# Conformer input chunks transposed by VectorE instead of TensorE, with the input, the sums of squares and the layer norm rescheduled

## The chip, the cores and the metric

One core of a Trainium2 chip runs the whole program. The metric is device microseconds of one execution. There are three runs of the kernel before and one execution with the profiler, and the times below name which of them they are. TensorE, VectorE (DVE in the rows), ScalarE (ACT), GpSimd (POOL) and SyncE (SP) each run their own instruction list in order and meet at semaphores.

## What is computed

One layer of a streaming encoder with 256 tokens and a model width of 2048, in float32. The part that matters here is its beginning:

```python
h = rms_norm(x, norm_mix)
c_q, c_kv, k_rope, u_in, gate_a, gate_b = split(h @ w_in)
y_a = mla_branch(...)                      # 16 heads, chunk-causal
# y_b: conformer convolution branch
a, g = split(u_in + b_conv_in, 2)          # 1024 channels each
u = a * sigmoid(g)
u = causal_depthwise_conv(u, w_dw, 31 taps) + b_dw
y_b = silu(layer_norm(u)) @ w_pw2 + b_pw2
x = x + (sigmoid(gate_a) * y_a + sigmoid(gate_b) * y_b) @ w_o
x = x + cross_attention(rms_norm(x), rms_norm(mem))   # 4 heads, 256 memory tokens
x = x + swiglu(rms_norm(x))
return rms_norm(x, norm_final)
```

## The kernel before, in words

**Tiles and passes.** Every product with a weight matrix is cut into chunks of 512 columns and these into tiles of two 128-row blocks. A tile passes through a ring of four slots: SyncE loads it into `raw`, ScalarE rounds it into `w_hi` (`split_hi`), VectorE subtracts to get `w_lo` (`split_lo`), and TensorE does three products for each block and each half of the tokens (lo x hi, hi x lo, hi x hi; lines 357 to 359), twelve to a tile. A slot is filled again once the tile four before it is done, so `split_hi` and `split_lo` for tile t + 4 stand at step t in each engine's list. The list of each engine is written out by hand: the same loops over chunks and t = 0 to 7 stand in all of them, and other work is put at a chosen t.

**The accumulator.** A chunk gathers in two PSUM banks, `acc[:, 0]` and `acc[:, 1]`, for the two halves of the tokens. There is no second pair: the first product of the next chunk into a bank waits for `acc_free[b]`, which ScalarE gives after copying the bank to `stage` (or elsewhere) at its t = 7, ahead of the split of that step.

**The start.** The first tile is cut in two halves so that the products can start early (`head_products`); TensorE runs `keep_busy(17)`, 17 products of the identity, before it. `x` comes in pieces (`x_piece`) between the first weight tiles on SyncE's queue, ScalarE and VectorE make the operand `mixT` from it two blocks at a time (`operand_hi`, `operand_lo`), and ScalarE also squares it into `sqT`. VectorE folds the 16 rows of squares to four (`fold_squares`, three adds of 128x1024), and TensorE sums over the partitions with eight one-column products against `ones` (`add_squares`, line 418; the trace has two records for each). The mean gives the factor that scales every later eviction. `fold_squares(1, ...)` and `add_squares(1)` do the same for the memory tokens, which GpSimd loads over `xs` during the conformer chunks: TensorE's part stands after tile 7 of conformer chunk 3, VectorE's at t = 3 and t = 5 of that chunk.

**The conformer input.** Four chunks c = 0 to 3 hold the two halves of `a` and of `g` in the order a0, g0, a1, g1. Each is evicted to `stage` token by channel and has to be turned to channel by token. TensorE does that with `turn_stage` (eight transposes of 128x128 into PSUM, line 369) at t = 1 of the next chunk. VectorE then adds the bias to the a half out of PSUM (`glu_input`, line 1350), ScalarE takes tanh of the g half (`sigmoid_turned`, line 884; c = 2, t = 2 for g0), and VectorE multiplies (`glu`, line 1359). The turned result, `uT`, feeds 31 taps of the convolution, which VectorE spreads over the attention pairs (20 taps, `taps`) and the first four memory chunks (11 taps, `late_taps`). In the fifth memory chunk (T_E + 32) the layer norm is done across TensorE, VectorE and ScalarE.

**The pairs and the memory chunks.** Eight pairs of heads follow (`gate_and_pair`), each with a gate chunk of eight tiles, q (2 tiles) and kv (2). In the last one, at t = 8 to 11, ScalarE and VectorE make the memory operands 0 to 3 into `mixT`, and 4 to 7 at t = 0 to 3 of the first memory chunk; TensorE waits for operand t before tile t there (`op_lo`). That chunk also holds the attention of the last pair.

Of the kernel before, what the change touches and what calls it, by code (L numbers as in the profile page):

```python
# [28 lines left out]
P = 128  # L29
# [35 lines left out]
Q_CQ, Q_CKV, Q_B, Q_C, Q_LAST = 0, 1, 2, 6, 13  # L65
Q_K, Q_D, Q_F, Q_G, Q_H = 14, 18, 22, 23, 27
# [20 lines left out]
def program(nc, x, xT, memT, positions, vecs, w_in, w_uq, w_ukv, w_dwT, w_pw2, b_pw2, w_o, w_q_mem, w_kv_mem,  # L87
# [10 lines left out]
    with ctx:  # L98
# [124 lines left out]
        g_ready = sem("g_ready")  # L223
# [46 lines left out]
        def _(sp):  # L270
# [67 lines left out]
        def _(pe):  # L338
# [114 lines left out]
            for c in range(4):  # L453
                for t in range(8):
# [7 lines left out]
                    if t == 1 and c > 0:  # L462
                        turn_stage(Q_B + c - 1, 2 * (S_B + c))
# [57 lines left out]
            def gate_and_pair(i, first, last=False):  # L521
                for t in range(8):
                    products(i * 12 + T_C, t, 8, mixT, 2 * t, 2, CH, i * 3 + C_C)
                    if first and t == 1:
                        turn_stage(Q_B + 3, 2 * (S_B + 4))
# [64 lines left out]
            for t in range(8):  # L590
                products(T_E + 32, t, 8, mixT, 2 * t, 2, CH, C_E + 4)
                if t == 1:
                    turn_stage(Q_K + 3, 2 * (S_K + 4))
                if t == 1:
# [18 lines left out]
            with pe.Fori(5, 8) as c:  # L613
# [149 lines left out]
        def _(act):  # L763
# [64 lines left out]

            act.wait_ge(x_head, 16)
            operand_hi(0, "norm_mix")  # L830
            act.wait_ge(raw_head, 16)
            fn(w_hi[:, 0, 0:CH], raw[:, 0, 0:CH], ACT.Copy).then_inc(hi_head, 1)
# [6 lines left out]
            for t in range(8):  # L839
                if t < 6:  # L840
                    if t % 2 == 0:
                        act.wait_ge(x_in[t // 2 + 1], 16)
                    operand_hi(t + 2, "norm_mix")
                if t == 7:
# [9 lines left out]
                for g in ((0, 1), (2, 3), (4,), (5,), (6, 7), (), (), ())[t]:  # L854
                    squares(g)
# [87 lines left out]
            def gate_and_pair(i, first, last=False):  # L943
                for t in range(12):
# [27 lines left out]
                    if first and t == 2:  # L972
                        act.wait_ge(g_ready, 1)
                        sigmoid_turned(1, Q_B + 3)
# [4 lines left out]
                    if last and t >= 8:  # L979
                        operand_hi(t - 8, "norm_mem")  # L980
# [31 lines left out]
            for t in range(8):  # L1012
                if t == 7:
                    act.wait_ge(r_ready, R_MEM + 1)
                    to_stage(C_E, T_E + 8, 2 * S_K, 2 * (Q_B + 4), R_MEM)
# [4 lines left out]
                if t < 4:  # L1020
                    operand_hi(t + 4, "norm_mem")
# [11 lines left out]
            for t in range(8):  # L1033
# [3 lines left out]
                if t == 1:  # L1037
                    keys_out(3, Q_K + 3)
                if t == 3:
# [13 lines left out]
            with act.Fori(5, 8) as c:  # L1053
# [185 lines left out]
        def _(dve):  # L1239
# [56 lines left out]
            def fold_squares(n, part):  # L1296
# [4 lines left out]
                else:  # L1301
                    dve.wait_ge(sq_done, 8 * n + 8)
                    V.tensor_tensor(sqT[:, 8:12, :], sqT[:, 8:12, :], sqT[:, 12:16, :], ALU.add).then_inc(sums_step, 1)
                sums[0] += 1
                if part == 1:
                    dve.wait_ge(sums_step, sums[0])
                    V.tensor_tensor(sqT[:, 0:4, :], sqT[:, 0:4, :], sqT[:, 8:12, :], ALU.add).then_inc(sq_added, 1)
# [14 lines left out]
            for t in range(16):  # L1322
# [4 lines left out]
                if t == 2 or t == 5:  # L1327
                    fold_squares(0, t // 4)
# [16 lines left out]
            def glu_input(c, q):  # L1345
                for g in range(2):
                    dve.wait_ge(turned, 2 * q + g + 1)
                    for k in range(2):
                        j = 4 * c + 2 * g + k
                        ins = V.tensor_scalar(uT[:, j, TAPS - 1:], tp[:, g, k * TOK:(k + 1) * TOK],  # L1350
                                              vcol("b_conv_in", j), None, ALU.add)
                    ins.then_inc(turned_out[g], 1)

            def glu(c, q):
# [599 lines left out]
```

## Time and profile before

| what | value |
|---|---|
| runs, median (lowest to highest of 3) | 1681.59 us (1680.79 to 1682.99) |
| the profiled execution, its own time | 1683.29 us |
| its span, first to last instruction | 1681.1 us |
| mean granted TensorE clock | 0.997 of full |
| TensorE busy | 1659.8 us, 99% |
| VectorE busy | 1111.0 us, 66% |
| ScalarE busy | 826.2 us, 49% |
| GpSimd busy | 102.0 us, 6% |

The page gives, for one profiled execution, the busy time of the engines, then the span in slices, the DMA queues, the chain of work that ended last, and the costliest groups of instructions. PE stands for the products of TensorE; a row of the timeline has the start, the duration, the engine, the line, the operation, and what ended the idle time before it in brackets. Products are pipelined, so two rows in sequence overlap; the distance of their starts is what one costs. The granted clock is a share of 2.4 GHz: 1.00 is 2.4 GHz, 0.50 is 1.2 GHz.

### The profile page before, as it was taken

To read this page: it belongs to the slowest core of one execution; us is meant where nothing else is said; L and a number is where in the kernel's file an instruction comes from. 1 tells how busy PE (TensorE), PEld (TensorE's weight loads), DVE (VectorE), ACT (ScalarE), POOL (GpSimd) and SP (SyncE) were. 2 spreads that over 40 slices of the span, in tenths; PEclk is the share of its full clock that TensorE was granted. 3 is DMA by queue.
4 is the path that set the end of the run, shared out by engine and by line. 5 is a ranking of instruction groups with operands and counts; after the bars stand their busy time and mean duration, and the time that the engine had idled before them with its cause. 6 is when DMAs were issued, how large, how long until landed. Compare 5 with 4: busy or idle time off the path is not lost.

```text
span 1681.1 us, 23696 instructions
## 1 busy us (share of the span) xinstructions
PE 1659.8 (99%) x7728; PEld 1381.2 (82%) x7728; DVE 1111.0 (66%) x1414; ACT 826.2 (49%) x1049; POOL 102.0 (6%) x152
## 2 busy tenths in 40 slices
PE   8999999999999999999999999999999999999998
PEld 6888888888888888878888788888888888888886
DVE  5546777768987457885558856666666666654453
ACT  6555565555645444555544644444444444344343
POOL 3100010001000000120001200000000000000000
PEclk9999999999999999999999999999999999999999
DMA  6865555555665655554435566666666666565563
GB/s 209 260 200 163 175 157 164 153 166 159 183 212 182 197 191 175 181 192 157 150 133 174 189 196 193 191 186 187 196 200 198 190 193 193 189 223 188 176 213 136
DMA packets 160481, 309.67 MB, mean 184 GB/s; under 512 B 10256, under 2 KB 16400, under 8 KB 160176
## 3 DMA queue, kind: packets, MB, share of 16 engines
q1 hardware_dynamic: 158240, 301.50, 58.2%
q0 software_dynamic: 1488, 6.42, 1.1%
q10 hardware_dynamic: 704, 1.11, 0.2%
q8 instruction: 29, 0.48, 0.1%
q14 instruction: 20, 0.16, 0.0%
HBM read 306.89 MB, written 2.10 MB: 184 GB/s over the span
## 4 chain that ended last, share of the span: by engine, by line
PE 90%; DVE 4%; issue 3%; ACT 2%; DMA 1%; SPq 0%; DVEq 0%; ACTq 0%; POOLq 0%; POOL 0%
PE acc L357 27%; PE acc L359 27%; PE acc L358 27%; DVE w_lo L1247 2%; PE tp L369 1%; DVE x_f L1572 1%; ACT w_hi L772 1%; DMA raw<-in_w_in_dram 1%; PE acc L563 1%; PE acc L565 1%; PE sc L492 1%; PE acc L564 1%; PE ov L516 0%; PE sc L497 0%; PE acc L544 0%
## 5 line engine op out<-in xcount | busy, mean ns | idle before, releaser
L1247 DVE TENSOR_TENSOR w_lo<-raw,w_hi 128x1024 fp32r<-128x1024 f32 (+3 forms) x591 | 718.1, 1220 | 464.1 <-ACT w_hi L772 455.4
L772 ACT ACTIVATE w_hi<-raw 128x1024 fp32r<-128x1024 f32 (+3 forms) x591 | 606.0, 1027 | 764.3 <-PE acc L359 727.7
L357 PE MATMUL acc<-w_hi,crossT 128*128 128x512 f32 x832 | 325.1, 391 | 0.9 <-DVEq L1590 0.8
L358 PE MATMUL acc<-w_lo,crossT 128*128 128x512 f32 x832 | 323.9, 389 | 0.0
L359 PE MATMUL acc<-w_hi,crossT 128*128 128x512 f32 x832 | 323.9, 389 | 0.0
L357 PE MATMUL acc<-w_hi,mixT 128*128 128x512 f32 x796 | 316.4, 397 | 4.5 <-DVE w_lo L1247 2.2
L359 PE MATMUL acc<-w_hi,mixT 128*128 128x512 f32 x796 | 311.2, 391 | 0.0
L358 PE MATMUL acc<-w_lo,mixT 128*128 128x512 f32 x796 | 310.7, 390 | 0.0
L357 PEld LDWEIGHTS acc<-w_hi,crossT 128*128 128x128 f32 x832 | 156.2, 188 | 34.8 <-issue 1.6
L357 PEld LDWEIGHTS acc<-w_hi,mixT 128*128 128x128 f32 x796 | 150.0, 188 | 40.5 <-issue 6.9
L359 PEld LDWEIGHTS acc<-w_hi,crossT 128*128 128x128 f32 x832 | 156.2, 188 | 32.8
L358 PEld LDWEIGHTS acc<-w_lo,crossT 128*128 128x128 f32 x832 | 156.2, 188 | 31.9
L359 PEld LDWEIGHTS acc<-w_hi,mixT 128*128 128x128 f32 x796 | 149.8, 188 | 31.8
L358 PEld LDWEIGHTS acc<-w_lo,mixT 128*128 128x128 f32 x796 | 150.1, 189 | 29.6
L1391 DVE SCALAR_TENSOR_TENSOR conv<-uT,wdwT,conv (+1 forms) x240 | 118.2, 493 | 19.5 <-DVE conv L1391 16.7
L358 PE MATMUL acc<-w_lo,actT 128*128 128x512 f32 x336 | 130.7, 389 | 0.0
L359 PE MATMUL acc<-w_hi,actT 128*128 128x512 f32 x336 | 130.7, 389 | 0.0
L357 PE MATMUL acc<-w_hi,actT 128*128 128x512 f32 x336 | 130.7, 389 | 0.0
L1699 DVE STREAM_TRANSPOSE row_bc<-stage 32x256 f32<-32x256 f32 x176 | 76.7, 436 | 3.6
L357 PEld LDWEIGHTS acc<-w_hi,actT 128*128 128x128 f32 x336 | 63.1, 188 | 13.2
L358 PEld LDWEIGHTS acc<-w_lo,actT 128*128 128x128 f32 x336 | 63.1, 188 | 13.2
L359 PEld LDWEIGHTS acc<-w_hi,actT 128*128 128x128 f32 x336 | 63.1, 188 | 13.0
(251 smaller groups left out, 1405.1 us busy)
## 6 DMA issues: line engine op xcount, KB each, us to landing
raw<-in_w_in_dram SPq DMA_DIRECT2D x103, 512.0 KB, 3.8
raw<-in_w_gate_dram SPq DMA_DIRECT2D x88, 512.0 KB, 4.2
raw<-in_w_up_dram SPq DMA_DIRECT2D x88, 512.0 KB, 3.8
raw<-in_w_down_dram SPq DMA_DIRECT2D x80, 512.0 KB, 4.2
raw<-in_w_kv_mem_dram SPq DMA_DIRECT2D x64, 512.0 KB, 4.0
raw<-in_w_o_dram SPq DMA_DIRECT2D x32, 512.0 KB, 4.0
raw<-in_w_q_mem_dram SPq DMA_DIRECT2D x32, 512.0 KB, 3.7
raw<-in_w_o_mem_dram SPq DMA_DIRECT2D x32, 512.0 KB, 3.7
```

The lines of the kernel that those rows point to most:

```text
L357: mm(o, lo, whi, start=first and k == 0, stop=False)
L358: mm(o, hi, wlo, start=False, stop=False)
L359: ins = mm(o, hi, whi, start=False, stop=end)
L369: ins = turn(tp[:, bank, j * P:(j + 1) * P], src, ident[:, :])
L492: mm(sc[:, h, at:at + keys], qnT[:, h, qs:qs + P], knT[:, h, 0:keys], start=qs == 0, stop=False, skip_group_check=True)
L563: mm(o, lo, w_hi[:, s, k * n:(k + 1) * n], start=first and k == 0, stop=False)
L564: mm(o, hi, w_lo[:, s, k * n:(k + 1) * n], start=False, stop=False)
L565: ins = mm(o, hi, w_hi[:, s, k * n:(k + 1) * n], start=False, stop=last and k == kt - 1)
L772: fn(w_hi[:, s, 0:width], raw[:, s, 0:width], ACT.Copy).then_inc(hi_done, 1)
L1247: V.tensor_tensor(w_lo[:, s, 0:width], raw[:, s, 0:width], w_hi[:, s, 0:width].bitcast(F32), ALU.subtract).then_inc(lo_done, 1)
L1391: ins = V.scalar_tensor_tensor(out=a, in0=u, scalar=wt, in1=a, op0=ALU.mult, op1=ALU.add)
L1699: ins = V.transpose(dst[:, :, :, 32 * i:32 * i + 32], src[:, :, :, 32 * j:32 * j + 32])
```

## The change

Five things are changed. **(1)** Three of the four conformer chunks (a0, g0, a1) are no longer turned by TensorE. VectorE transposes `stage` straight into `uT` (a halves) or `conv` (g0) with 16 transposes of 32x256, three at each of t = 0 to 3 and two at t = 4 and 5 of the next chunk; at t = 6 it adds the bias in place. ScalarE takes tanh of g0 in place at c = 2, t = 6 (before: t = 2), and VectorE multiplies the first half at c = 3, t = 7 (before: c = 2, t = 3). The fourth chunk, g1, stays with TensorE. **(2)** The squares are folded to one row instead of four, with two more adds on VectorE as a third part; the sum on TensorE is two products instead of eight. For x the parts stand at t = 2, 4 and 5 (before: 2 and 5), for the memory tokens at t = 3, 5 and 6 (before: 3 and 5). **(3)** At the start ScalarE rounds the first half tile ahead of the first operand, the last piece of x is queued ahead of tile 4 instead of tile 6, and 13 products of the identity run instead of 17. **(4)** Of the memory operands, 0 and 1 are made in the last pair (t = 9 and 11) and 2 to 7 at t = 0 to 5 of the first memory chunk. **(5)** The late taps and the layer norm come one memory chunk later.

```diff
-                if t in (2, 4, 6):
-                    x_piece(2 * t, 2 * t + 4, x_in[t // 2])
+                if t == 2:
+                    x_piece(4, 8, x_in[1])
+                if t == 4:
+                    x_piece(8, 12, x_in[2])
+                    x_piece(12, 16, x_in[3])
...
-            keep_busy(17)
+            keep_busy(13)
...
                 for b in range(NB):
-                    for k in range(4):
-                        ins = mm(xt[:, b:b + 1], sqT[:, k, b * P:(b + 1) * P], ones[:, :], start=k == 0, stop=k == 3)
+                    ins = mm(xt[:, b:b + 1], sqT[:, 0, b * P:(b + 1) * P], ones[:, :], start=True, stop=True)
...
-                    if t == 1 and c > 0:
-                        turn_stage(Q_B + c - 1, 2 * (S_B + c))
...
-                for g in ((0, 1), (2, 3), (4,), (5,), (6, 7), (), (), ())[t]:
+                for g in ((0, 1), (2,), (3, 4), (5, 6), (7,), (), (), ())[t]:
                     squares(g)
...
                     if t == 7:
-                        q = Q_CKV if c == 0 else Q_B + c - 1
-                        act.wait_ge(turned, 2 * q + 2)
                         if c == 0:
+                            act.wait_ge(turned, 2 * Q_CKV + 2)
                             act.wait_ge(kr_ready, 1)
+                        else:
+                            act.wait_ge(u_turned, c)
...
-                    if c == 2 and t == 2:
+                    if c == 2 and t == 6:
                         act.wait_ge(half_r_ready, 2)
-                        sigmoid_turned(0, Q_B + 1)
+                        act.wait_ge(u_turned, 2)
+                        for k in range(4):
+                            ins = fn(conv[:, k, :], conv[:, k, :], ACT.Tanh, scale=0.5, bias=half_bg[:, k:k + 1])
+                        ins.then_inc(tanh_done, 1)
...
-                    if last and t >= 8:
-                        operand_hi(t - 8, "norm_mem")
+                    if last and t in (9, 11):
+                        operand_hi(t // 2 - 4, "norm_mem")
...
-                if t < 4:
-                    operand_hi(t + 4, "norm_mem")
+                if t < 6:
+                    operand_hi(t + 2, "norm_mem")
...
-                    V.tensor_tensor(sqT[:, 0:4, :], sqT[:, 0:4, :], sqT[:, 8:12, :], ALU.add).then_inc(sq_added, 1)
+                    V.tensor_tensor(sqT[:, 0:4, :], sqT[:, 0:4, :], sqT[:, 8:12, :], ALU.add).then_inc(sums_step, 1)
+                    sums[0] += 1
+                if part == 2:
+                    dve.wait_ge(sums_step, sums[0])
+                    V.tensor_tensor(sqT[:, 0:2, :], sqT[:, 0:2, :], sqT[:, 2:4, :], ALU.add).then_inc(sums_step, 1)
+                    sums[0] += 1
+                    dve.wait_ge(sums_step, sums[0])
+                    V.tensor_tensor(sqT[:, 0, :], sqT[:, 0, :], sqT[:, 1, :], ALU.add).then_inc(sq_added, 1)
...
+            def square_turns(t, dst):
+
+                for n in range((0, 3, 6, 9, 12, 14, 16, 16)[t], (3, 6, 9, 12, 14, 16, 16, 16)[t]):
+                    i, j = n // 4, n % 4
+                    src = stage[32 * i:32 * i + 32, :, :].rearrange("p b (k c) -> p b k c", c=P)
+                    to = dst[32 * j:32 * j + 32, :, :].rearrange("p k (b t) -> p b k t", b=NB)
+                    ins = V.transpose(to[:, :, :, 32 * i:32 * i + 32], src[:, :, :, 32 * j:32 * j + 32])
+                return ins
+
+            def u_turn(t, c):
+
+                if t == 0:
+                    dve.wait_ge(stage_full, 2 * (S_B + c + 1))
+                if t < 6:
+                    ins = square_turns(t, uT[:, 2 * c:2 * c + 4, TAPS - 1:] if c != 1 else conv[:, 0:4, :])
+                if t == 5:
+                    ins.then_inc(u_turned, 1)
+                if t == 6 and c != 1:
+                    dve.wait_ge(u_turned, c + 1)
+                    for j in range(2 * c, 2 * c + 4):
+                        ins = V.tensor_scalar(uT[:, j, TAPS - 1:], uT[:, j, TAPS - 1:], vcol("b_conv_in", j), None,
+                                              ALU.add)
+                    ins.then_inc(u_ready, 1)
...
                     split_lo(T_B + 8 * c, t + 4)
...
-                    if c == 1 and t == 2:
-                        glu_input(0, Q_B)
-                    if c == 2 and t == 3:
-                        glu(0, Q_B + 1)
-                    if c == 3 and t == 2:
-                        glu_input(1, Q_B + 2)
-                    if c == 3 and t in (3, 5):
-                        fold_squares(1, t // 4)
+                    if c > 0:
+                        u_turn(t, c - 1)
+                    if c == 3 and t == 7:
+                        glu(0)
+                    if c == 3 and t in (3, 5, 6):
+                        fold_squares(1, (0, 1, 2)[(3, 5, 6).index(t)])
```

## Rows read from the trace of the kernel before

**Rows 1.** The page's first part: busy us (share of the span) xinstructions

```profile
PE 1659.8 (99%) x7728; PEld 1381.2 (82%) x7728; DVE 1111.0 (66%) x1414; ACT 826.2 (49%) x1049; POOL 102.0 (6%) x152
```

**Rows 2.** Waits of TensorE, whole span: total us, times, longest us

```profile
PE acc L357 <- DVE w_lo L1247: 2.2, 1, 2.2
PE xt L418 <- DVE sqT L1307: 2.1, 1, 2.1
```

**Rows 3.** Timeline of TensorE: start us, us, engine, line, operation, tile, count, idle

```profile
84.32 1.03 PE L369 MATMUL tp<-ident,stage 128*128 128x128 f32 x8
85.11 0.48 PE L357 MATMUL acc<-w_hi,mixT 128*128 128x512 f32 x1
```

**Rows 4.** Groups of VectorE by shape: busy us, mean ns, idle before

```profile
L1572 DVE STREAM_TRANSPOSE x_f<-stage 32x256 f32<-32x256 f32 x96 | 41.8, 436 | 1.8
L1530 DVE TENSOR_TENSOR stage<-stage,gates 128x512 f32<-128x512 f32 x8 | 5.1, 683 | 0.0
L1627 DVE TENSOR_SCALAR probs_m<-probs_m,rowinv 128x256 f32<-128x256 f32 x8 | 2.5, 351 | 0.1
```

**Rows 5.** Timeline of TensorE at the first sum of squares

```profile
31.82 3.29 PE L418 MATMUL xt<-ones,sqT 128*128 128x1 f32 x16 [2.13 <-DVE sqT L1307]
34.97 0.77 PE L357 MATMUL acc<-w_hi,mixT 128*128 128x512 f32 x1
...
38.96 0.40 PE L357 MATMUL acc<-w_hi,mixT 128*128 128x512 f32 x1
39.66 0.31 PE L443 MATMUL acc<-w_hi,mixT 128*128 128x320 f32 x1
```

**Rows 6.** Windows at the start; after length and engines: granted clock, DMA, GB/s

```profile
12.00:16.00 4.00, 3.30 (x13) 2.47 (x14) 2.58 (x4) 3.68 (x6) 3.58 (x6) 1.00 1.04 395
24.00:28.00 4.00, 4.00 (x19) 3.31 (x19) 3.94 (x6) 4.00 (x8) 0.00 (x0) 1.00 0.41 121
...
33.00:34.00 1.00, 1.00 (x6) 1.00 (x6) 0.00 (x0) 0.00 (x0) 0.00 (x0) 0.50 0.43 49
39.00:40.00 1.00, 1.00 (x7) 0.85 (x6) 0.00 (x0) 0.47 (x3) 0.00 (x0) 1.00 0.00 0
```

**Rows 7.** Timeline of VectorE before the first sum of squares

```profile
30.53 1.23 DVE L1307 TENSOR_TENSOR sqT<-sqT 128x1024 f32<-128x1024 f32 x1
```

**Rows 8.** Timeline in chunk 2 of the conformer input: ScalarE, then TensorE

```profile
111.95 1.28 ACT L884 ACT_TABLE_LOAD   x1
...
114.69 1.07 ACT L772 ACTIVATE w_hi<-raw 128x1024 fp32r<-128x1024 f32 x1
...
123.11 0.69 ACT L897 ACTIVATE stage<-acc,rfac 128x512 f32<-128x512 f32 x1 [0.30 <-PE acc L359]
...
124.21 0.39 PE L357 MATMUL acc<-w_hi,mixT 128*128 128x512 f32 x1
```

**Rows 9.** Timeline of the last pair's end: ScalarE, VectorE, TensorE

```profile
417.94 1.06 ACT L772 ACTIVATE w_hi<-raw 128x1024 fp32r<-128x1024 f32 x1 [0.20 <-ACT q_tok L957]
418.91 0.89 ACT L822 ACTIVATE mixT<-xs,vecT 128x256 fp32r<-128x256 f32 x2
419.71 1.50 ACT L966 ACTIVATE kv_tok<-acc,rfac 128x512 f32<-128x512 f32 x2
...
420.18 1.27 DVE L1292 SCALAR_TENSOR_TENSOR mixT<-xs,vecT,mixT 128x256 fp32r<-128x256 f32 x2
...
420.56 0.47 PE L357 MATMUL acc<-w_hi,mixT 128*128 128x512 f32 x1 [0.36 <-ACTq L969]
```

**Rows 10.** Timeline around the second sum of squares: VectorE, then TensorE

```profile
142.79 1.23 DVE L1247 TENSOR_TENSOR w_lo<-raw,w_hi 128x1024 fp32r<-128x1024 f32 x1 [1.49 <-ACT w_hi L772]
...
145.19 1.22 DVE L1307 TENSOR_TENSOR sqT<-sqT 128x1024 f32<-128x1024 f32 x1
...
146.88 1.84 PE L418 MATMUL xt<-ones,sqT 128*128 128x1 f32 x16
148.58 0.49 PE L357 MATMUL acc<-w_hi,mixT 128*128 128x512 f32 x1
```

More of the change, by code:

```diff
@@ L222, in program @@
         kr_step = sem("kr_step")
-        g_ready = sem("g_ready")
+        g_ready, u_turned, u_ready, tanh_done = (sem(n) for n in ("g_ready", "u_turned", "u_ready", "tanh_done"))
         q_ready, kv_ready = sem("q_ready"), sem("kv_ready")
@@ L593, in _ @@
                     turn_stage(Q_K + 3, 2 * (S_K + 4))
+            for t in range(8):
+                products(T_E + 40, t, 8, mixT, 2 * t, 2, CH, C_E + 5)
                 if t == 1:
@@ L612, in _ @@
                         ins.then_inc(ln_back, 1)
-            with pe.Fori(5, 8) as c:
+            with pe.Fori(6, 8) as c:
                 for t in range(8):
@@ L843, in _ @@
                     operand_hi(t + 2, "norm_mix")
+                if t == 3:
+                    act.wait_ge(x_in[3], 16)
                 if t == 7:
@@ L1038, in _ @@
                     keys_out(3, Q_K + 3)
+            for t in range(8):
+                if t == 7:
+                    values_out(1, C_E + 5, T_E + 48)
+                split_hi(T_E + 40, t + 4)
                 if t == 3:
@@ L1052, in _ @@
                             .then_inc(convT_hi, 1)
-            with act.Fori(5, 8) as c:
+            with act.Fori(6, 8) as c:
                 for t in range(8):
@@ L1300, in fold_squares @@
                     V.tensor_tensor(sqT[:, 0:4, :], sqT[:, 0:4, :], sqT[:, 4:8, :], ALU.add).then_inc(sums_step, 1)
-                else:
+                    sums[0] += 1
+                if part == 1:
                     dve.wait_ge(sq_done, 8 * n + 8)
                     V.tensor_tensor(sqT[:, 8:12, :], sqT[:, 8:12, :], sqT[:, 12:16, :], ALU.add).then_inc(sums_step, 1)
-                sums[0] += 1
-                if part == 1:
+                    sums[0] += 1
                     dve.wait_ge(sums_step, sums[0])
-                    V.tensor_tensor(sqT[:, 0:4, :], sqT[:, 0:4, :], sqT[:, 8:12, :], ALU.add).then_inc(sq_added, 1)
+                    V.tensor_tensor(sqT[:, 0:4, :], sqT[:, 0:4, :], sqT[:, 8:12, :], ALU.add).then_inc(sums_step, 1)
+                    sums[0] += 1
+                if part == 2:
+                    dve.wait_ge(sums_step, sums[0])
+                    V.tensor_tensor(sqT[:, 0:2, :], sqT[:, 0:2, :], sqT[:, 2:4, :], ALU.add).then_inc(sums_step, 1)
+                    sums[0] += 1
+                    dve.wait_ge(sums_step, sums[0])
+                    V.tensor_tensor(sqT[:, 0, :], sqT[:, 0, :], sqT[:, 1, :], ALU.add).then_inc(sq_added, 1)
             def mean_of_folded(n, norm):
@@ L1326, in _ @@
                     split_lo(T_A, ahead, TW if ahead < 8 or ahead >= 16 else 2 * (COL_U - COL_KV))
-                if t == 2 or t == 5:
-                    fold_squares(0, t // 4)
+                if t in (2, 4, 5):
+                    fold_squares(0, (0, 1, 2)[(2, 4, 5).index(t)])
                 if t == 6:
@@ L1343, in _, with glu @@
                                        gain=[vcol("norm_cq", 2 * g + k) for k in range(2)])
[L1345 to L1354, printed above, removed]
-                dve.wait_ge(turned_out[0], q + 1)
-                dve.wait_ge(turned_out[1], q + 1)
+            def square_turns(t, dst):
[18 more added lines that the diff above has]
+                    ins.then_inc(u_ready, 1)
+            def glu(c):
+                dve.wait_ge(u_ready, c + 1)
+                if c == 0:
+                    dve.wait_ge(tanh_done, 1)
+                else:
+                    dve.wait_ge(turned_out[0], Q_B + 1)
+                    dve.wait_ge(turned_out[1], Q_B + 1)
                 for j in range(4 * c, 4 * c + 4):
@@ L1442, in gate_and_pair @@
                         attention(t, i - 1, i + (Q_C - 1))
-                    if last and t >= 8:
-                        operand_lo(t - 8, "norm_mem", G_MEM + t - 7)
+                    if last and t in (9, 11):
+                        operand_lo(t // 2 - 4, "norm_mem", G_MEM + t // 2 - 3)
                     at = share_first if first else share_last if last else share
@@ L1467, in _ @@
                 split_lo(T_E, t + 4)
-                if t < 4:
-                    operand_lo(t + 4, "norm_mem", G_MEM + t + 5)
+                if t < 6:
+                    operand_lo(t + 2, "norm_mem", G_MEM + t + 3)
                 if t == 2:
@@ L1475, in _ @@
                     attention(7, PAIRS - 1, Q_LAST)
-                late_taps(0, t)
-            with dve.Fori(1, 4) as c:
+            with dve.Fori(1, 5) as c:
                 for t in range(8):
                     split_lo(c * 8 + T_E, t + 4)
-                    late_taps(c, t)
+                    late_taps(c - 1, t)
             for t in range(8):
-                split_lo(T_E + 32, t + 4)
+                split_lo(T_E + 40, t + 4)
                 if t == 1:
@@ L1508, in _ @@
                             .then_inc(convT_lo, 1)
-            with dve.Fori(5, 8) as c:
+            with dve.Fori(6, 8) as c:
                 for t in range(8):
```

16 lines of the change are left out of this document (8 added, 8 removed).

## The prediction

> **What bounds the kernel now.** I read the page's busy line first: TensorE is busy for 99% of the span, VectorE for 66%, ScalarE for 49% [rows 1]. So TensorE sets the time: every instruction taken off it is gained in full unless it then waits, and VectorE and ScalarE count only where TensorE waits for them. Next I read the waits of TensorE: the two largest single ones are a weight tile that comes late at the start and the first sum of squares, 2.2 and 2.1 us [rows 2]. Then I went through the timeline at each place that the diff touches, asking who is late there by how much.
>
> The profiled execution took 1683.29 us, 1681.1 of it span; the median of the runs is 1681.59, 1.70 lower. I add the changes to the profiled time and take 1.70 off at the end. A measurement can tell about 0.2%, or 3.4 us, from no change.
>
> **1. Three turns leave TensorE.** One turn of a stage is eight transposes: they start at 84.32, the next product at 85.11, and that product takes 0.09 longer than the usual 0.39 [rows 3], so 0.88 us. Three of them: **-2.6 us**. Nothing hides them now, and nothing takes their place at their old positions. The price moves to VectorE: 16 transposes of 32x256 for each chunk at 0.436 us [rows 4], 7.0 us a chunk. The Trainium skill's page "VectorE: DVE Perf Modes" speaks against this trade in "Rules for kernel authors" (128x128 belongs to TensorE where PSUM will do as target), but in "The three transpose paths" it prices a 128x128 bf16 block at 311 ns on VectorE. The trace does not agree with that price: 7.0 us for eight fp32 blocks is 0.87 each. By the page's price, as an estimate, a chunk would cost VectorE 2.5 us, and term 4 below would be about 0.9 lower.
>
> **2. The first sum of squares.** TensorE waits 2.13 us for VectorE's last add, then does sixteen one-column records from 31.82 to 34.97 and a tile of twelve products until 39.66: 7.84 us in all [rows 5]. That is slow because the granted clock is at 0.50, its lower level (1.2 GHz), from about 32 on, and back at 1.00 (2.4 GHz) at 39 [rows 6]. The change cuts the records from sixteen to four, but VectorE must add twice more before them. The last add of 1024 elements ends at 31.76 [rows 7]; an add of 512 costs 0.68 [rows 4], one of 256 some 0.4 (a scalar operation of that width costs 0.35 [rows 4]); back to back with a gap that is 1.1. One square that ScalarE now does a step earlier adds about 0.2. Sending the last input pieces ahead of two weight tiles does not help VectorE, which is busy for 3.94 of the 4.00 us from 24 on [rows 6]; the weight tile behind them may come some tenths later, at most 0.5 more. So the sum is ready 1.3 us later, and the wait grows. If the clock falls as before, four records take 0.8 at the half level, and as before nine products pass at that level in 4.0 us (34.97 to 38.96 [rows 5]); the other three take 0.7. That is 5.5 against 7.84, less 1.3: **-1.0 us**. If the clock stays up, 0.45 + 2.72 = 3.2, and the gain is 3.3; if it stays down for the whole tile and the sum is 1.8 late, nothing. Fewer fill-in products and the swapped order at the very start are worth nothing: tile 1 waits for its weights anyway [rows 2], and the waits behind it are set by VectorE.
>
> **3. Tanh now stands in front of an eviction.** Before, the four tanh of the first half stood early in chunk 2, five tiles before the accumulator had to be emptied. Now they stand at t = 6, straight ahead of ScalarE's copies of the accumulator at t = 7, and TensorE's next chunk waits for these (acc_free). The detour of table load and four tanh is 114.69 - 111.95 = 2.74 us. The first copy now starts at 123.11 after 0.30 of idle and ends 0.41 before TensorE's next chunk starts at 124.21 [rows 8]; handing over takes 0.18 (the first of the two copies from 419.71 ends near 420.38, and the product follows at 420.56, [rows 9]). So 2.74 - 0.30 - 0.23 = **+2.2 us** of new wait. If the table were in place already only 1.44 remain, and the wait is 0.9; with late data from VectorE it is 2.5. The copy of the next tile's weights behind it has slack.
>
> **4. The second sum of squares.** Now TensorE goes from the last tile of chunk 3 straight into the sixteen records (146.88 to 148.58, 1.70 us) because VectorE's last add ended 0.47 before [rows 10]. After the change VectorE has in that chunk, besides eight splits, sixteen transposes, five adds instead of three, and four bias adds that stand between the split of t = 6 and the last two adds. Count from the start of the chunk. A tile takes 2.72 (146.88 - 124.21, less 0.88, over 8). A split can start 1.38 after its tile (142.79 against 141.41 worked out [rows 8, 10]) and takes 1.15 when work follows; three transposes 1.31. Steps 0 to 2 fit, 2.46 in 2.72. Step 3 starts at 12.26 and with the first fold (1.22) ends at 16.0; step 4 at 18.0; step 5 with the two folds (2.45) at 22.5; step 6: split 1.15, four bias adds of 0.35 [rows 4], last two adds 1.15, ends at 26.2. TensorE is done at 21.76. It **waits 4.5 us**. With no lag at all step 6 can only start at 20.4, so the wait is at least 2.35 by order alone. What stands behind it: everything on TensorE, with nothing to fill. After the wait four records at the half level (0.8) and, if the clock falls as at the first sum, nine products in 4.0 us that need 2.05: 1.95 lost. Sum 4.5 + 0.8 + 1.95 - 1.70 = **+5.6 us**; with the clock up 4.5 + 0.45 - 1.70 = 3.25; at the bound by order 1.1; with one microsecond more of lag 6.5.
>
> **5. Memory operands later.** Before, operands 0 to 3 of the memory tokens were made in the last pair, 4 to 7 in the first memory chunk four tiles ahead. Now it is two and then two tiles ahead. The copies of q_tok no longer stand behind an operand pair, but operand 0 now follows the split at 417.94, and its low half ends at about 420.5, when TensorE starts today (420.56, after a wait for the copy of kv_tok) [rows 9]: no gain. Operand 1: ScalarE's copies of kv end at about 420.65, two splits follow (0.2 wait, 0.95 each), the operand pair 0.80 ends at 423.55; VectorE's split of the last tile ends at 424.25, the low halves at 425.05. TensorE wants them at 420.56 + 2.72 = 423.28: a new wait of 1.8. Of the later ones, each is ready 1.06 + 1.23 + 0.89 = 3.2 after a tile ends, in a tile of 2.72 [rows 9, 10]: only the attention work that TensorE does between tiles covers that, and at operand 5 there is none: 0.8, and 0.1 at operand 6. **+2.7 us**, between 0 (if the operands slip through) and 3.5.
>
> **6. At nothing.** Layer norm a chunk later: TensorE had no wait in that chunk, and its instructions are the same. It is hidden by splits that run ahead; were that cover gone, it would cost what VectorE lags, under 1 us. The late taps move by one chunk likewise. SP's queue is passed only by the input pieces.
>
> **Sum.** -2.6 - 1.0 + 2.2 + 5.6 + 2.7 = **+6.9 us**: profiled 1690.2, median 1688.5.
>
> **Rivals.** (A) *The clock stays up at both sums.* For it: after the 2.2 us wait for the first weights [rows 2] it was at 1.00 (12 to 16, [rows 6]), and there are far fewer one-column records. Against: the new idle of 4.5 us is twice the longest wait of the trace. Then -2.6 - 3.3 + 2.2 + 3.25 + 2.7 = +2.2, 1683.8, not slower by what can be told. It decides at whether the granted clock is 1.00 behind the sums. The Trainium skill's "TensorE: Matmul & The Clock Gate" ("Why this matters for your kernels") names idle stretches between bursts of matmuls as what brings the lower clock back; by that rule A falls at the second sum and the sum stays at +6.9, and the first sum of the trace agrees [rows 6]. (B) *VectorE lags less than I add up*, so that the second sum comes at its bound by order, the clock stays up there and the memory waits halve: -2.6 - 1.0 + 2.2 + 1.1 + 1.3 = +1.0, 1682.6. For: the steps are added up from single rows, without any overlap but that of the splits. Against: the lengths themselves are rows of this trace [rows 4, 10]. (C) *The waits of 3 and 5 lower the clock too*, twice 1.95: +10.8, 1692.4. (D) *All terms at their lower ends*, the first clock loss gone and every new wait covered or short: -2.6 - 3.3 + 0.9 + 1.1 = -3.9, 1677.7. For: the work taken off TensorE is certain; against: it needs the tanh, the operands and VectorE all in time.
>
> **How the numbers follow.** Forecast 0.56, A 0.18, B 0.09, C 0.12, D 0.05. Slower by over 0.2% holds the forecast, C and 0.04 of A: 0.72; within: 0.23; faster: 0.05. The range from 1683.0 to 1691.5 takes in the forecast with its bounds and most of A, and leaves out D, most of B and the upper part of C.
>
> **What would show it.** In the changed kernel: three turns fewer on TensorE; a wait of TensorE for the last add of sqT of 4 to 5 us at the end of chunk 3 (term 4; under 1 us would sink the forecast), with the granted clock at 0.50 behind it (1.00 means A); a wait of about 2 us for ScalarE's copy to stage at the start of chunk 3 (3); waits of TensorE for mixT of 1.8 and 0.8 us in the first memory chunk (5); the first sum ready near 33 us (2).

## The result, and the profile after

The changed kernel takes **1692.57 us** (median of 4 executions, 1689.34 to 1693.12) against 1682.22 (4 executions, 1680.79 to 1682.99): a ratio of 1.0058 [1.0046, 1.007]. It is slower, as forecast, but by 10.4 us instead of 6.9, and 1692.57 lies above the upper end of the range, 1691.5.

The profiled execution is the quickest of the four: 1689.34 us, 6.05 above the profiled one of before. Five more executions of the same kernel gave 1692.39 to 1693.93, and the profiled one of these, called "again" below, took 1693.13. So there are two traces of the changed kernel, one short and one typical, and the reading below uses both.

The page of the changed kernel, first part (answers [rows 1]), then its waits of TensorE (total us, times, longest us; answers [rows 2]):

```profile
PE 1656.9 (98%) x7672; PEld 1375.9 (82%) x7672; DVE 1133.1 (67%) x1466; ACT 826.7 (49%) x1049; POOL 103.0 (6%) x152
```

```profile
PE xt L420 <- DVE sqT L1326: 7.4, 2, 4.2
PE acc L360 <- DVE mixT L1304: 3.2, 3, 1.5
PE acc L360 <- ACTq L905: 2.2, 1, 2.2
PE acc L360 <- DVE w_lo L1259: 2.2, 1, 2.2
```

TensorE has 56 records and 2.9 us of work less. The waits of [rows 2] are joined by three that were forecast: the second sum (4.2 of the 7.4), the memory operands (3.2) and ScalarE's copy (2.2).

Timeline of TensorE in the short execution: start us, us, engine, line, operation, count, idle before and who ended it. The rows answer to [rows 5], [rows 8], [rows 10] and [rows 9]:

```profile
33.24 0.82 PE L420 MATMUL xt<-ones,sqT 128*128 128x1 f32 x4 [3.20 <-DVE sqT L1326]
38.48 0.38 PE L445 MATMUL acc<-w_hi,mixT 128*128 128x320 f32 x1 [0.17 <-ACTq L855]
123.16 0.47 PE L360 MATMUL acc<-w_hi,mixT 128*128 128x512 f32 x1 [2.22 <-ACTq L905]
149.34 0.87 PE L420 MATMUL xt<-ones,sqT 128*128 128x1 f32 x4 [4.17 <-DVE sqT L1326]
150.07 0.77 PE L360 MATMUL acc<-w_hi,mixT 128*128 128x512 f32 x1
174.19 0.33 PE L563 MATMUL acc<-w_hi,cqT 128*128 128x384 f32 x1
423.66 0.50 PE L360 MATMUL acc<-w_hi,mixT 128*128 128x512 f32 x1 [1.52 <-DVE mixT L1304]
427.81 0.50 PE L360 MATMUL acc<-w_hi,mixT 128*128 128x512 f32 x1 [1.09 <-DVE mixT L1304]
443.07 0.50 PE L360 MATMUL acc<-w_hi,mixT 128*128 128x512 f32 x1 [0.54 <-DVE mixT L1304]
458.99 1.04 PE L372 MATMUL tp<-ident,stage 128*128 128x128 f32 x8
```

The same places in the typical execution ("again"), with the products behind the two waits, which answer to the 0.39 of [rows 8]:

```profile
33.70 0.61 PE L420 MATMUL xt<-ones,sqT 128*128 128x1 f32 x4 [3.64 <-DVE sqT L1326]
38.59 0.30 PE L445 MATMUL acc<-w_hi,mixT 128*128 128x320 f32 x1
123.55 0.54 PE L360 MATMUL acc<-w_hi,mixT 128*128 128x512 f32 x1 [2.22 <-ACTq L905]
123.90 0.63 PE L361 MATMUL acc<-w_lo,mixT 128*128 128x512 f32 x1
...
151.39 1.01 PE L420 MATMUL xt<-ones,sqT 128*128 128x1 f32 x4 [4.18 <-DVE sqT L1326]
152.26 0.77 PE L360 MATMUL acc<-w_hi,mixT 128*128 128x512 f32 x1
...
157.53 0.59 PE L360 MATMUL acc<-w_hi,mixT 128*128 128x512 f32 x1
177.72 0.33 PE L563 MATMUL acc<-w_hi,cqT 128*128 128x384 f32 x1
427.17 0.50 PE L360 MATMUL acc<-w_hi,mixT 128*128 128x512 f32 x1 [1.52 <-DVE mixT L1304]
462.57 1.04 PE L372 MATMUL tp<-ident,stage 128*128 128x128 f32 x8
```

Two more rows of the kernel before, for two of the marks used below (the first product of q of the first pair, and the transposes behind the products of the first memory chunk):

```profile
171.39 0.33 PE L563 MATMUL acc<-w_hi,cqT 128*128 128x384 f32 x1
453.49 1.04 PE L369 MATMUL tp<-ident,stage 128*128 128x128 f32 x8
```

From these marks the time can be booked stretch by stretch: how much later each mark comes than before, less what the marks ahead of it already had. The marks are the starts of tile 8 (its first product is the 128x320 one), of chunk 3 (the product that waits for ScalarE's copy), of the product behind the second sum, of q of the first pair (128x384), of the first memory chunk, and of the transposes in it.

| stretch of TensorE's list | forecast | short (1689.34) | typical (1693.13) |
|---|---|---|---|
| start to tile 8 (first sum) | -1.0 | -1.18 | -1.07 |
| to chunk 3: two turns out, tanh wait in | +0.4 | +0.13 | +0.41 |
| to the product behind the second sum | +2.7 | +2.54 | **+4.34** |
| to q of the first pair: the clock behind the sum | +1.95 | +1.31 | **+2.65** |
| to the first memory chunk | 0 | +0.30 | +0.28 |
| first memory chunk | +2.7 | +2.40 | +2.47 |
| the rest of the span | 0 | +0.20 | +0.32 |
| outside the span | 0 | +0.35 | +0.44 |
| sum | +6.8 | +6.05 | +9.84 |

(The forecast's 6.9 is 6.8 without its roundings.) The two executions have the same waits, but for the first sum (3.20 and 3.64); what sets them apart stands in the main in the two bold cells. Windows of the typical and then of the short execution, after length and engines: granted clock, DMA, GB/s (answer to [rows 6]):

```profile
124.00:126.00 2.00, 2.00 (x6) 1.55 (x5) 0.56 (x1) 1.23 (x2) 0.00 (x0) 0.50 0.15 55
153.00:155.00 2.00, 2.00 (x7) 1.52 (x6) 0.81 (x3) 0.00 (x0) 0.00 (x0) 0.50 0.58 144
```

```profile
124.00:126.00 2.00, 2.00 (x11) 1.65 (x10) 0.95 (x1) 1.02 (x1) 0.00 (x0) 1.00 0.05 20
153.00:155.00 2.00, 2.00 (x10) 1.63 (x10) 0.00 (x0) 0.47 (x1) 0.00 (x0) 1.00 0.34 129
```

In the typical execution the granted clock is at 0.50 (1.2 GHz) from 123.8 to about 127.2, behind the wait for ScalarE's copy, and from 151.1 to 157.9 at and behind the second sum. In the short one it stays at 1.00 (2.4 GHz) at chunk 3, and behind the sum it is back by 152.9.

### The profile page after: what moved, and what is told of

Same layout as the page of the kernel before. It is cut to its first block, busy times and chain, and to the rows that moved or that the text cites. A ratio compares the mean times of both kernels' runs of the same rounds, so it can differ in the third digit from the quotient of the medians.

```text
span 1686.8 us, 23662 instructions
## 1 busy us (share of the span) xinstructions
PE 1656.9 (98%) x7672; PEld 1375.9 (82%) x7672; DVE 1133.1 (67%) x1466; ACT 826.7 (49%) x1049; POOL 103.0 (6%) x152
## 4 chain that ended last, share of the span: by engine, by line
PE 89%; DVE 5%; issue 2%; ACT 2%; DMA 1%; SPq 0%; DVEq 0%; ACTq 0%; POOLq 0%; POOL 0%
PE acc L360 27%; PE acc L362 26%; PE acc L361 26%; DVE w_lo L1259 3%; PE tp L372 1%; DVE x_f L1607 1%; ACT w_hi L774 1%; DMA raw<-in_w_in_dram 1%; PE acc L563 1%; PE acc L565 1%; PE acc L564 1%; PE sc L492 1%; PE ov L516 0%; PE sc L497 0%; PE acc L543 0%
## 5 line engine op out<-in xcount | busy, mean ns | idle before, releaser
L361 PEld LDWEIGHTS acc<-w_lo,crossT 128*128 128x128 f32 x832 | 156.2, 188 | 31.5
```

The costliest lines, as they stand in the source:

```text
L361: mm(o, hi, wlo, start=False, stop=False)
```

## The experiments

**Theory:** the four waits are as big as the traces say, and the miss is the clock: in most executions it falls behind the 2.2 us wait for the copy as well, and stays down longer behind the second sum. **Rivals:** some edit priced at nothing (the start, the layer norm, the late taps) costs the missing 3 to 4 us; or the turns bring less than 2.6. Each edit below is made on the changed kernel, unless another is named. Medians of before lay between 1682.55 and 1682.71 beside all of them.

**The changed kernel again.** No edit.

> The changed kernel, unaltered, for more executions of it. Theory 1 (the new waits let TensorE's clock fall, and where the falls come differs from execution to execution): 1689 to 1693 us, median near 1692, and the longer an execution, the lower its mean granted clock, about 1.7 us for each 0.001. Theory 2 (what the profiled execution lacks against the others lies outside the chip's engines or in the transfers): the same times, but the same mean clock in short and in long executions.

1693.13 us (1692.39 to 1693.93, 5 executions), 1.0065 [1.0051, 1.0079]; its trace is the typical one above. It is the base of the differences that follow. The mean granted clock bears the expectation out only in part: it is 0.996 in the short execution and 0.993 to 0.995 in the other eight, but among these eight it does not follow the time (0.995 at 1693.13, 0.994 at 1692.39).

**Tanh out of the way of the copy.**

```diff
-                    if c == 2 and t == 6:
+                    if c == 3 and t == 4:
```

> Only the four tanh of the first half are moved, from t = 6 of chunk 2, ahead of the eviction, to t = 4 of chunk 3. If the wait of 2.2 us at the start of chunk 3 is made by their place, it goes in full: 1690.4 us, and 1688 or less if that wait also lets the clock fall in most executions. If it is made by VectorE's transposes coming late (the rival), the wait stays and the time is 1692.5.

1688.56 us (1688.28 to 1689.19), 1.0038 [1.0024, 1.0052]: -4.6. The wait of line 905 is gone, and the clock is at 1.00 at the start of chunk 3. The wait before the second sum grows in return, as TensorE comes there earlier. Waits of this kernel:

```profile
PE xt L420 <- DVE sqT L1326: 8.1, 2, 5.0
```

So the tanh cost more than its wait, though part of what it gave back is lost again in the next wait.

**The last two adds ahead of step 6.** The third part of the fold directly behind the second, so that the split of t = 6 and the four bias adds come after it.

```diff
-                    if c == 3 and t in (3, 5, 6):
-                        fold_squares(1, (0, 1, 2)[(3, 5, 6).index(t)])
+                    if c == 3 and t == 3:
+                        fold_squares(1, 0)
+                    if c == 3 and t == 5:
+                        fold_squares(1, 1)
+                        fold_squares(1, 2)
```

> Only the last part of the second fold is moved, from t = 6 (behind a split and four bias adds) to t = 5, directly behind the part before it. If half of the wait of 4.2 us comes from this order and half from the load of the transposes, 2.0 to 2.2 us of wait remain: 1690.5 us, or down to 1688 if the clock then no longer falls there. If the order does not matter because VectorE is simply full (the rival), the wait stays at 4 us and the time at 1692.5.

1688.38 us (1688.16 to 1689.91), 1.0038 [1.0024, 1.0052]: -4.75. The wait halves, and in this execution the clock stays at 1.00 behind it: the product behind the records lasts 0.48, not 0.77. (Nor does it fall at chunk 3 here, which the edit does not reach, so not all that this execution gains is the edit's.) Timeline of TensorE:

```profile
150.54 0.61 PE L420 MATMUL xt<-ones,sqT 128*128 128x1 f32 x4 [2.11 <-DVE sqT L1326]
151.01 0.48 PE L360 MATMUL acc<-w_hi,mixT 128*128 128x512 f32 x1
```

**Memory operands at their old places.**

```diff
-                    if last and t in (9, 11):
-                        operand_hi(t // 2 - 4, "norm_mem")
+                    if last and t >= 8:
+                        operand_hi(t - 8, "norm_mem")
...
-                if t < 6:
-                    operand_hi(t + 2, "norm_mem")
+                if t < 4:
+                    operand_hi(t + 4, "norm_mem")
```

`operand_lo` is moved back with it.

> Only the operands of the memory tokens go back to their places of before: 0 to 3 in the last pair, 4 to 7 at t = 0 to 3 of the first memory chunk. If the three waits for mixT (3.2 us) come from the later place, they go, and the two small waits for the copies of q_tok and kv_tok (0.9 us together) return: 1690.2 us. If VectorE's load is behind them (the rival, since the late taps are gone from there, it should not be), they stay: 1692.5.

1689.52 us (1686.83 to 1690.61), 1.0044 [1.003, 1.0058]: -3.6. No wait for mixT is left, and the waits of before stand there again:

```profile
420.20 0.47 PE L543 MATMUL acc<-w_hi,ckvT 128*128 128x512 f32 x1 [0.53 <-ACTq L968]
423.51 0.47 PE L360 MATMUL acc<-w_hi,mixT 128*128 128x512 f32 x1 [0.32 <-ACTq L977]
456.42 1.04 PE L372 MATMUL tp<-ident,stage 128*128 128x128 f32 x8
```

From 423.51 to 456.42 it is 32.91, as before the change (420.56 to 453.49: 32.93), against 35.33 and 35.40 in the two traces of the changed kernel. So this edit is worth 2.4 to 2.5 by the rows. Where the other microsecond of the median lies is not shown: the profiled execution, at 1686.83 the quickest of its five, is one in which the clock does not fall at chunk 3.

**All three together.** The last three edits in one kernel.

> The three moves of e2_tanh, e3_fold and e4_mem together. If the three waits and the clock behind them are separate losses, the three gains add up: 1692.8 - 4.3 - 4.4 - 3.3 = 1680.8 us, faster than the kernel before (1682.6). If they share one loss (one fall of the clock counted more than once), less goes than the sum: 1684 us or more.

1682.82 us (1681.63 to 1684.85, 11 executions), 1.0005 [0.9996, 1.0014]: -10.3, level with before. The three single gains add to 12.9, so neither 1680.8 nor 1684 came true. Some of it is lost because TensorE, no longer held at chunk 3, waits 2.91 at the second sum instead of the 2.11 with the fold alone, and the clock falls there again (0.73 for the first product):

```profile
145.70 0.61 PE L420 MATMUL xt<-ones,sqT 128*128 128x1 f32 x4 [2.91 <-DVE sqT L1326]
146.17 0.73 PE L360 MATMUL acc<-w_hi,mixT 128*128 128x512 f32 x1
```

**The wait before the second sum filled.** The wait stays, but TensorE works on identity products in it, whose results nobody reads. This takes away the clock's part alone.

```diff
+                        keep_busy(16)
                         add_squares(1)
```

> The changed kernel with 16 products of the identity on TensorE, about 3.6 us, in the wait of 4.2 us ahead of the second sum; nothing else is moved, so VectorE's last add comes as late as before. If the wait costs twice, once as time and once through the clock (1.2 GHz for 6.8 us behind it in e1_again), only the second part goes: 1689.5 us, and the granted clock stays at 1.00 behind the sum. If the clock is not what the change lost there, 1692.8.

1689.62 us (1688.50 to 1690.26), 1.0044 [1.003, 1.0058]: -3.5. VectorE's last add still ends the wait, but the records now last 0.61 instead of 1.01, and the clock is at 1.00 behind them. Timeline of TensorE, then a window:

```profile
124.53 0.47 PE L360 MATMUL acc<-w_hi,mixT 128*128 128x512 f32 x1 [2.22 <-ACTq L906]
148.01 3.73 PE L390 MATMUL ov<-ident 128*128 128x128 f32 x32
152.36 0.61 PE L420 MATMUL xt<-ones,sqT 128*128 128x1 f32 x4 [0.61 <-DVE sqT L1327]
175.60 0.33 PE L564 MATMUL acc<-w_hi,cqT 128*128 128x384 f32 x1
```

```profile
154.00:156.00 2.00, 2.00 (x10) 1.64 (x10) 0.78 (x3) 0.06 (x1) 0.00 (x0) 1.00 0.63 152
```

From chunk 3 to q of the first pair it is 51.07 (124.53 to 175.60), against 54.17 in the base: 3.1 less.

**The tanh wait filled.** The same with nine products at the end of chunk 2.

```diff
+                    if t == 7 and c == 2:
+                        keep_busy(9)
```

> The changed kernel with 9 products of the identity, about 2 us, in the wait ahead of chunk 3 that the tanh make. If that wait lowers the clock in most executions (1.2 GHz for 3.3 us in e1_again), 1.7 us go: 1691.2 us, and the clock stays at 1.00 at the start of chunk 3. If its whole price is the 2.2 us of waiting, 1692.8.

1690.29 us (1689.05 to 1690.98), 1.0048 [1.0035, 1.0062]: -2.8. The copy is as late as ever (the 2.2 us are now 2.17 of filling and 0.21 of wait), and no product at the start of chunk 3 runs at the half level:

```profile
122.17 2.17 PE L390 MATMUL ov<-ident 128*128 128x128 f32 x18
124.55 0.47 PE L360 MATMUL acc<-w_hi,mixT 128*128 128x512 f32 x1 [0.21 <-ACTq L907]
150.75 1.02 PE L420 MATMUL xt<-ones,sqT 128*128 128x1 f32 x4 [4.18 <-DVE sqT L1328]
```

From chunk 3 to the second sum it is 26.20 (124.55 to 150.75), against 27.84 in the base: 1.64 less. So the edit itself is worth 1.6 by the rows; where the rest of the 2.8 lies is not shown.

These two runs carry the conclusion: the operands that TensorE waits for come no sooner, so what the edits bring in the stretches behind the two waits can only be clock. The intervals of their ratios overlap that of the base a little, but all ten executions of the two (1688.50 to 1690.98) lie below the lowest of the base's five (1692.39), and of all nine of the changed kernel only the short one lies as low (the next is 1692.24).

**The sum a chunk earlier.** Tanh and memory operands as above, and the squares of the memory tokens (ScalarE) and all three folds (VectorE) in chunk 2.

```diff
-                    if c == 3 and t < 4:
+                    if c == 2 and t < 4:
...
-                    if c == 3 and t in (3, 5, 6):
-                        fold_squares(1, (0, 1, 2)[(3, 5, 6).index(t)])
+                    if c == 2 and t >= 5:
+                        fold_squares(1, t - 5)
```

> As e5_all, but the squares of the memory tokens and all three parts of their fold stand a whole chunk earlier, in chunk 2 (t = 0 to 3 and t = 5 to 7). TensorE's second sum stays where it is and should find its operand ready: no wait, no fall of the clock there, 2.2 us less than e5_all: 1678.6 us. If the transposes themselves are too much for VectorE, waits for w_lo or for stage appear in chunks 2 and 3 instead and the time stays near e5_all.

1677.74 us (1676.57 to 1679.59, 11 executions), 0.9975 [0.9966, 0.9984]: with all the waits that the change made (but the first sum's) taken out, it is faster than before, and 5.1 below the three moves together, where 2.2 had been expected. By the rows, from tile 8 to q of the first pair, it is 127.88 instead of 131.98: a wait of 2.91 and the fall of the clock behind it are gone. TensorE goes into the records without waiting:

```profile
143.85 0.50 PE L420 MATMUL xt<-ones,sqT 128*128 128x1 f32 x4
```

**The three turns put back.** On that kernel, eight transposes of the identity at t = 1 of chunks 1 to 3, where the turns stood.

```diff
+                    if t == 1 and c > 0:
+                        pe.wait_ge(turned_out[0], Q_CKV + 1)
+                        pe.wait_ge(turned_out[1], Q_CKV + 1)
+                        for g in range(2):
+                            for j in range(4):
+                                turn(tp[:, g, j * P:(j + 1) * P], ident[:, :], ident[:, :])
```

> The kernel of e8_early with the turns' work put back on TensorE: eight transposes of the identity, whose result nobody reads, at t = 1 of chunks 1 to 3, where the stages were turned before. If three turns are worth 0.88 us each on TensorE, 2.6 us more than e8_early: 1680.3 us. If they had been hidden (the rival), 1677.7.

1680.38 us (1679.75 to 1682.96, 11 executions), 0.9992 [0.9983, 1.0001]: +2.64, three times the 0.88 of term 1. By the rows, from tile 8 to the second sum, it is 107.23 instead of 104.70, 2.53 more.

**The first wait filled too.** On the kernel with the sum a chunk earlier, 13 identity products before the first sum.

```diff
+                    keep_busy(13)
                     add_squares(0)
```

> The kernel of e8_early with 13 products of the identity, about 2.9 us, in TensorE's wait ahead of the first sum of squares. If the fall of the clock behind that sum (1.2 GHz for 6.7 us in e8_early) is made by the idle time ahead of it, 3.4 us go: 1674.4 us, and the granted clock stays at 1.00 from 30 us on. If it is made by the one-column products, or if the products of the identity delay the sum, nothing goes: 1677.7 us or more.

1675.84 us (1675.77 to 1676.75), 0.9964 [0.9951, 0.9978], the best of all and faster than both kernels. Timeline of TensorE:

```profile
30.27 3.06 PE L390 MATMUL ov<-ident 128*128 128x128 f32 x26
33.66 0.61 PE L420 MATMUL xt<-ones,sqT 128*128 128x1 f32 x4 [0.33 <-DVE sqT L1327]
...
37.41 0.38 PE L446 MATMUL acc<-w_hi,mixT 128*128 128x320 f32 x1 [0.27 <-ACTq L856]
```

Tile 8 starts at 37.41 (39.15 in the trace without the filling), 1.7 sooner, though the sum itself comes 0.6 later in this execution (33.66 against 33.08): from the sum to tile 8 it is 3.75 instead of 6.07, 2.3 less. The medians differ by 1.9. I had expected 3.4, half of the 6.7 at the half level; but that level begins at 32.2, inside the wait, where it costs nothing, and tile 8 now waits 0.27 for ScalarE's copy.

**Layer norm and late taps at their old places.** Both go back by one memory chunk on TensorE, ScalarE and VectorE.

```diff
-            with pe.Fori(6, 8) as c:
+            with pe.Fori(5, 8) as c:
...
+                late_taps(0, t)
-            with dve.Fori(1, 5) as c:
+            with dve.Fori(1, 4) as c:
...
-                    late_taps(c - 1, t)
+                    late_taps(c, t)
...
```

> The changed kernel with the late taps and the layer norm back in their memory chunks of before (0 to 3 and 4); the operands stay late. If that part is worth nothing, 1692.8 us. The rival: VectorE, with taps again in the chunk whose operands are late, makes those waits longer: 1693.5 us or more.

1692.44 us (1689.54 to 1693.73), 1.0059 [1.0045, 1.0072]: no difference of the whole that can be told. The rival's mechanism is there all the same: the wait at one of the later operands is 1.18 instead of 0.54, a further one of 0.35 joins it at 454.07, and the stretch from the first memory chunk to its transposes takes 36.49 (427.23 to 463.72) instead of 35.40. So the later taps spare about 1.1 in that chunk; at the end of the span the two traces are 0.5 apart (1691.0 and 1690.5). The wait that grew:

```profile
447.27 0.50 PE L360 MATMUL acc<-w_hi,mixT 128*128 128x512 f32 x1 [1.18 <-DVE mixT L1298]
```

**The start of before.** Input pieces, fill-in products and the order of the first split and operand as they were.

```diff
-                if t == 2:
-                    x_piece(4, 8, x_in[1])
-                if t == 4:
-                    x_piece(8, 12, x_in[2])
-                    x_piece(12, 16, x_in[3])
+                if t in (2, 4, 6):
+                    x_piece(2 * t, 2 * t + 4, x_in[t // 2])
...
-            keep_busy(13)
+            keep_busy(17)
...
```

> The changed kernel with the start of before: 17 products of the identity, the first operand ahead of the first half tile on ScalarE, the last piece of x queued ahead of tile 6. If the start is worth nothing, 1692.8 us. The rival: the last piece of x ahead of tile 4 holds up a weight tile and so VectorE's sum by about 0.4 us, and fewer products of the identity let the clock fall at 12 us: 1692 us or less without them.

1691.54 us (1689.28 to 1692.21), 1.0053 [1.0039, 1.0067]: 1.6 lower, with overlapping intervals, so inconclusive, though it lies where the rival put it (1692 or less). Timeline of TensorE:

```profile
32.27 1.01 PE L417 MATMUL xt<-ones,sqT 128*128 128x1 f32 x4 [3.36 <-DVE sqT L1323]
```

The sum is ready 1.0 to 1.4 sooner than in the two traces of the changed kernel, but in this execution the half level lasts from 31.5 to 38.3 (3.4 us in the base), and tile 8 starts at 38.40, only 0.2 before the base's 38.59. In every other trace with the new start the first sum stands at 33.08 or later, so the new start does delay it. That does not explain the miss, as the stretch to tile 8 came out as forecast in both traces (-1.18 and -1.07 for -1.0).

## Why the prediction was wrong in its size

**What came as argued.** The direction, and the waits that it named, but for the smallest one. Term 1: 2.64 of 2.6. Term 3, the wait: 2.22 of 2.2, by the chain that was laid out. Timeline of ScalarE in the short execution (answers to [rows 8]):

```profile
119.40 1.28 ACT L917 ACT_TABLE_LOAD   x1
120.69 1.70 ACT L917 ACTIVATE conv<-conv,half_bg 128x256 f32<-128x256 f32 x4
122.30 1.47 ACT L902 ACTIVATE stage<-acc,rfac 128x512 f32<-128x512 f32 x2
```

Term 4, the wait: 4.17 and 4.18 of 4.5, with the split and the bias adds ahead of the last two adds on VectorE, in the short execution (answers to [rows 10]):

```profile
145.96 1.22 DVE L1259 TENSOR_TENSOR w_lo<-raw,w_hi 128x1024 fp32r<-128x1024 f32 x1
147.10 1.13 DVE L1384 TENSOR_SCALAR uT<-uT,vecT 128x256 f32<-128x256 f32 x4
148.15 0.68 DVE L1323 TENSOR_TENSOR sqT<-sqT 128x512 f32<-128x512 f32 x1
148.86 0.42 DVE L1326 TENSOR_TENSOR sqT<-sqT 128x256 f32<-128x256 f32 x1
```

Term 5: 2.4 to 2.5 of 2.7. Operand 0 waits 1.52, which only takes the place of the waits for ScalarE's copies, as argued; operand 1 waits 1.09 where 1.8 was forecast, operand 5 0.54 (0.8), operand 6 not at all (0.1). Term 6: nothing of the whole time, as far as can be told; in the one trace made for it the later taps spare 1.1 in the first memory chunk, so term 5 would be larger without them. Term 2 came out at -1.07 and -1.18 for -1.0, but not in its parts: the sum is ready at 33.24 and 33.70, 0.1 to 0.6 later than forecast, and the half level behind it lasts 3.4 us instead of the 6.8 of before, which gives about as much back. That this size was met is luck: with the same start and a wait of 3.15 to 3.64, the half level lasts 6.8 us in the profiled executions of the fold, the filled second sum and the filled tanh, and tile 8 starts there at 39.55 to 39.75, where it stood before (39.66).

**The step that failed is the price of the clock**, in two places. In term 3 the 2.2 us stood as a pure wait, and the fall behind it was left to rival C at 0.12. In the typical execution it comes: 3.3 us at 0.50 cost half of that, 1.65, and the stretch to the second sum costs 4.34 for 2.7. In term 4 the 1.95 behind the sum was read from one stretch, the nine products of [rows 5]; the typical execution has thirteen products behind the sum at that level (from 152.26, the last from 157.53) and loses 2.65. Together 2.3 of the 3.0 us by which the typical execution exceeds the forecast; the rest is 1.0 us scattered over stretches priced at nothing (first pairs, end of the span and outside it), less 0.3 from smaller terms. The two filling runs show the same prices from the other side: removing the falls should bring 1.65 and about 3.1 (2.65 and the slower records), and the stretches behind the waits are 1.64 and 3.10 shorter. Their medians fall by more, 2.8 and 3.5.

**The rivals.** Rival C gave 1692.4 and is close in time, but only half of it is true: the waits for memory operands do not lower the clock in any trace, the tanh wait often does. A is out: the clock falls behind the second sum in both traces. B and D are out: the waits are near their forecast sizes. The rows of before held both outcomes for a wait as long as the tanh's: the clock fell at the 2.13 of the first sum and did not behind the 2.2 for the first weights [rows 2, 5, 6]. The prediction weighed these two for A only, and not for the tanh wait, which is where the typical execution departs most from the forecast. By the Trainium skill's "TensorE: Matmul & The Clock Gate" ("Why this matters for your kernels") idle stretches between bursts of matmuls bring the lower clock back. The trace agrees at the second sum (4.17 and 4.18 of idle, 0.50 behind it); at the tanh wait the two traces differ. The range was wrong too: its upper end, 1691.5, cut off C though the forecast's own clock term rested on a single stretch.

## What to carry to other kernels

Price a new wait of the bounding engine twice: its length, and the work behind it at the lower clock, with the range wide enough for both the case in which the clock falls and that in which it holds. Work taken off the bounding engine pays only if what replaces it is ready in time: the turns were worth the forecast 2.6 us here, and 1677.74 instead of 1692.57 was a matter of where tanh, folds and operands stand. Where a wait can't be removed, filling it with work whose result nobody reads can keep the clock: it brought 1.9 to 3.5 us in the medians at three places, and 1.6 to 3.1 by the rows of the stretches behind them.

## What the runs showed of the hardware that was not expected

**The same wait, two outcomes.** A wait of 2.22 us for ScalarE's copy was followed by some 3.3 us at 0.50 in four profiled executions (the base, the filled second sum, the layer norm and the start put back) and by 1.00 in three (the short one, the fold, the memory operands). The 2.11 left at the second sum in the fold's run was followed by 1.00, the 2.13 at the first sum of before by 6.8 us at 0.50. What decides this is open; no run was made for it.

**Spread.** Executions of the changed kernel lie between 1689.34 and 1693.93. With both sums and the tanh free of unfilled waits over 1 us, five executions lie within 1.0 us (1675.77 to 1676.75). That the falls of the clock make the spread fits this, but is argued, not shown.

**A fall that costs nothing.** In the short execution the clock is at 0.50 from 13 to 16.4 us as well, and the first sum still comes earlier (33.24) than in the base without that fall (33.70), since TensorE waits for VectorE there in either case.

**The table load.** The Trainium skill's "ScalarE: Activation LUTs" ("What ACT_TABLE_LOAD costs") gives about 1283 ns for the load and 1380 more for a drain. The trace agrees with the first, 1.28, and shows nothing of the second behind it: the load starts at 119.40 and the first tanh at 120.69.
